# Expert products of a mixture-of-experts layer with 96 resting columns in place of 128

## What was changed

The products of the experts name columns 0 to 95 of `xe` and `hT` as the resting operand, and rows 0 to 95 of the PSUM bank as the result. The moving operand is as it was. The memsets of the 32 spare columns of `hT` and the semaphore `zero_set` are removed.

```diff
-        y_left, zero_set = sem("y_left"), sem("zero_set")
+        y_left = sem("y_left")
...
                 gp.dma_start(xn_rows.rearrange("(b p) d -> p b d", p=P), xn).then_inc(xn_out, 16)
-                gp.wait_ge(unit_used, U_MOE + 4 + NBUF)
-                for t in hT_hi + hT_lo:
-                    nc.gpsimd.memset(f32(t[:, :, PLACES:P]), 0.0).then_inc(zero_set, 1)
...
-                        ins = mm3(bank, xe_hi[:, k, :], xe_lo[:, k, :], w_hi[:, buf, w], w_lo[:, buf, w],
-                                  k == 0, k == KD - 1)
+                        ins = mm3(bank[0:PLACES], xe_hi[:, k, 0:PLACES], xe_lo[:, k, 0:PLACES], w_hi[:, buf, w],
+                                  w_lo[:, buf, w], k == 0, k == KD - 1)
...
                 if c == 0:
-                    pe.wait_ge(zero_set, 4)
                     pe.wait_ge(y_scaled, 2 * q + 2)
...
-                        ins = mm3(pb[4 + nn], hT_hi[c % 2][:, t, :], hT_lo[c % 2][:, t, :], w_hi[:, buf, w],
-                                  w_lo[:, buf, w], c == 0 and t == 0, c == LAST and t == 3)
+                        ins = mm3(pb[4 + nn][0:PLACES], hT_hi[c % 2][:, t, 0:PLACES], hT_lo[c % 2][:, t, 0:PLACES],
+                                  w_hi[:, buf, w], w_lo[:, buf, w], c == 0 and t == 0, c == LAST and t == 3)
```

More of the change, by code:

```diff
@@ L2107, in down_last @@
                         pe.wait_ge(split_ready, UPE * q + (U_MOE + n + 1))
-                    ins = mm3(pb[4 + nn], hT_hi[LAST % 2][:, t, :], hT_lo[LAST % 2][:, t, :], w_hi[:, buf, w],
-                              w_lo[:, buf, w], False, t == 3)
+                    ins = mm3(pb[4 + nn][0:PLACES], hT_hi[LAST % 2][:, t, 0:PLACES], hT_lo[LAST % 2][:, t, 0:PLACES],
+                              w_hi[:, buf, w], w_lo[:, buf, w], False, t == 3)
                     if (t, nn) == (3, 0):
@@ L2266, in first_pe @@
                     k, w = 2 * n + kk, slice(kk * 512, kk * 512 + 512)
-                    ins = mm3(pb[0], xe_hi[:, k, :], xe_lo[:, k, :], pre_hi[n][:, w], pre_lo[n][:, w], k == 0,
-                              k == KD - 1)
+                    ins = mm3(pb[0][0:PLACES], xe_hi[:, k, 0:PLACES], xe_lo[:, k, 0:PLACES], pre_hi[n][:, w],
+                              pre_lo[n][:, w], k == 0, k == KD - 1)
                 ins.then_inc(unit_used, 1)
```

## What the kernel has to compute

```python
D_MODEL, SEQ, D_FF, N_EXPERTS, TOP_K = 1024, 256, 3584, 8, 2

def _moe(h, router, w_gate, w_up, w_down):
    ...
    def expert_block(args):
        xb, e = args
        return (jax.nn.silu(xb @ w_gate[e]) * (xb @ w_up[e])) @ w_down[e]

    yg = lax.map(expert_block, (xg, blk_exp)).reshape(cap, D)
    out = jnp.zeros((T, D), h.dtype).at[buf_tok].add((yg * buf_gate[:, None]).astype(h.dtype))
    return out.reshape(B, S, D)
```

## Where the time went without the edit

| | |
|---|---|
| Time, median of three runs | 1515.23 us |
| Span of the profiled execution | 1511.8 us |
| TensorE products (PE), busy | 1497.7 us, 99% of the span |
| TensorE weight loads (PEld), busy | 1234.1 us, 82% |
| VectorE (DVE), busy | 1264.4 us, 84% |
| ScalarE (ACT), busy | 1100.5 us, 73% |
| GpSimd (POOL), busy | 25.8 us, 2% |
| Read from HBM | 447.37 MB |
| Chain of work that ended last | TensorE 93% of the span; lines 320 to 322 (`mm3`) 26%, 25%, 25% |

### One profiled run, no edit

How to read it: one execution, slowest core, us unless ns; L and a number is a source line. 1 busy time by engine, 2 the same in 40 slices (tenths; PEclk the granted TensorE clock), 3 DMA queues, 4 the chain that set the end, 5 groups by cost and what they waited for, 6 DMA issues and landing times.

```text
span 1511.8 us, 22222 instructions
## 1 busy us (share of the span) xinstructions
PE 1497.7 (99%) x7288; PEld 1234.1 (82%) x7288; DVE 1264.4 (84%) x1562; ACT 1100.5 (73%) x1397; POOL 25.8 (2%) x25
## 2 busy tenths in 40 slices
PE   9999999999999999999999999999999999999997
PEld 7778888888877778888888888888888888888886
DVE  5578676766677689999999999999999999999997
ACT  6565555555567767887888888888788888788886
POOL 0000000000000000000000000000000000000000
PEclk9999999999999999999999999999999999999999
DMA  9533364555555369999999999999999999999970
GB/s 343 190 114 133 143 251 169 212 203 196 189 172 181 140 223 401 413 393 398 389 368 391 381 377 378 379 376 375 380 395 366 382 392 361 388 390 360 411 278 30
DMA packets 193512, 454.00 MB, mean 300 GB/s; under 512 B 8208, under 2 KB 12176, under 8 KB 193200
## 3 DMA queue, kind: packets, MB, share of 16 engines
q1 hardware_dynamic: 190848, 443.72, 78.7%
q0 software_dynamic: 2608, 9.57, 2.3%
HBM read 447.37 MB, written 5.90 MB: 300 GB/s over the span
## 4 chain that ended last, share of the span: by engine, by line
PE 93%; DVE 0%; ACT 0%; issue 0%; ACTq 0%
PE bank L320 26%; PE bank L322 25%; PE bank L321 25%; PE bank L1551 6%; PE bank L1554 3%; PE bank L2082 1%; PE bank L392 1%; PE bank L1526 0%; PE bank L1374 0%; PE bank L1365 0%; PE bank L1847 0%; PE bank L378 0%; PE bank L1404 0%; PE bank L1355 0%; PE bank L1528 0%; PE bank L2198 0%
## 5 line engine op out<-in xcount | busy, mean ns | idle before, releaser
L333 DVE TENSOR_TENSOR w_lo<-ring_low,w_hi 128x1024 fp32r<-128x1024 f32 (+2 forms) x442 | 532.1, 1216 | 85.8 <-ACT w_hi L329 58.1
L329 ACT ACTIVATE w_hi<-ring_low 128x1024 fp32r<-128x1024 f32 (+2 forms) x442 | 465.5, 1055 | 131.9 <-PE bank L322 124.7
L333 DVE TENSOR_TENSOR w_lo<-ring,w_hi 128x1024 fp32r<-128x1024 f32 x330 | 397.2, 1222 | 35.2 <-ACT w_hi L329 12.4
L329 ACT ACTIVATE w_hi<-ring 128x1024 fp32r<-128x1024 f32 x328 | 346.5, 1061 | 81.3 <-PE bank L322 81.3
L320 PE MATMUL bank<-w_hi,xe_hi 128*128 128x512 f32 x888 | 350.4, 395 | 0.0
L322 PE MATMUL bank<-w_hi,xe_lo 128*128 128x512 f32 x888 | 346.1, 390 | 0.0
L321 PE MATMUL bank<-w_lo,xe_hi 128*128 128x512 f32 x888 | 345.5, 389 | 0.0
L322 PEld LDWEIGHTS bank<-w_hi,xe_lo 128*128 128x128 f32 x888 | 166.7, 188 | 35.4
L320 PEld LDWEIGHTS bank<-w_hi,xe_hi 128*128 128x128 f32 x888 | 166.8, 188 | 33.4 <-DVE w_lo L333 0.5
L321 PEld LDWEIGHTS bank<-w_lo,xe_hi 128*128 128x128 f32 x888 | 166.9, 188 | 33.0
L320 PE MATMUL bank<-w_hi,hT_hi 128*128 128x512 f32 x448 | 175.8, 392 | 0.0
(11 more groups left out here) (348 smaller groups left out, 1669.7 us busy)
## 6 DMA issues: line engine op xcount, KB each, us to landing
ring<-m_gate_dram SPq DMA_DIRECT2D x72, 1024.0 KB, 6.8
ring_low<-m_down_dram SPq DMA_DIRECT2D x72, 1024.0 KB, 6.6
ring<-m_up_dram SPq DMA_DIRECT2D x56, 1024.0 KB, 7.0
ring_low<-m_up_dram SPq DMA_DIRECT2D x56, 1024.0 KB, 6.7
ring_low<-m_gate_dram SPq DMA_DIRECT2D x40, 1024.0 KB, 6.3
ring<-m_down_dram SPq DMA_DIRECT2D x40, 1024.0 KB, 6.6
ring_low<-f_gate_dram SPq DMA_DIRECT2D x14, 1024.0 KB, 5.5
ring_low<-f_up_dram SPq DMA_DIRECT2D x14, 1024.0 KB, 6.6
```

The costliest lines, as they stand in the source:

```text
L329: nc.scalar.activation(w_hi[:, buf, 0:width], src, ACT.Copy).then_inc(hi_ready, 1)
L333: nc.vector.tensor_tensor(w_lo[:, buf, 0:width], src, f32(w_hi[:, buf, 0:width]), ALU.subtract).then_inc(split_ready, 1)
```

## Forecast, written ahead of the run

TensorE's stream of products was taken to bound the expert stage. The 25 ns won per load become idle time and the 0.8 us of memsets lie far from the end, so the sum is near zero: 1514.5 us, range 1501 to 1519 us.

## Timing with the edit

The kernel now needs 0.61% more time.

The change makes the kernel slower: 1523.42 us median of four runs (1523.2 to 1524.62) against 1515.28 us (1513.42 to 1515.89), a ratio of 1.0061 with a 95% interval of 1.0047 to 1.0076. The profiled span grows from 1511.8 to 1521.7 us.

The account below looks back on a forecast made before the run.

Parts of the forecast that it names:

- What bounds the stage: Expert stage, last 950 us: TensorE's stream of products sets the pace, busy throughout a 100 us stretch, one product per 0.227 us.
- The load at 96 columns, estimated at 163 ns: Expert stage: the weight load shortens from 188 to some 163 ns; the 25 ns won become idle time.
- The zeros and the wait for them: Four memsets on GpSimd, 0.8 us once, far from the end; the wait is passed long before it is read.
- so a load of under 227 ns holds up nothing here: Expert stage: full loads under 256-column products follow 190 ns apart, so loads hidden under 227 ns products delay nothing.
- The rival that made it faster: Expert products: 13 ns above 512 columns shrink by a quarter, 3.3 ns each, 13 us, so 1502 us; chance of faster 0.24.
- The rival that made it slower: Expert products: 96-column load loses a quick form, 10 ns beyond the pitch, 40 us, so 1555 us; chance of slower 0.12.

## Looking back

### Why the prediction was wrong

The forecast was 1514.5 us, that is, no difference (the 0.7 us by which it lies under the median of 1515.23 us before have no term of their own); the kernel took 1523.42 us, 0.6% more. The main cause: products that rest on 96 columns follow each other 230.0 ns apart where those on 128 columns follow each other 226.7 ns apart, from start to start (the pitch). This was measured on TensorE alone, with no other engine, no DMA and no wait beside it (sixty products in 13.80 us against 13.60). In the full kernel the mean is 227.08 ns before and 230.01 ns after, over 3,899 pairs: 11.4 us, of which 1.6 us came back at breaks in the stream, where transposes stand between the products. The span grew by 9.9 us.

- **What bounds the stage.** Said to be TensorE's stream of products. It held: the loss per product went into the span nearly one to one, and ScalarE's wait for TensorE grew from 164.3 to 172.5 us.
- **The load at 96 columns, estimated at 163 ns.** Its record is 162 ns long.
- **The zeros and the wait for them, said to be worth nothing.** With both put back and the products left narrow, the kernel took 1523.52 us, as without.
- **"so a load of under 227 ns holds up nothing here".** This is the step that failed. From a load that stays hidden under the product before it, it concluded that the pitch stays at 227 ns, and so a change of pitch was no term of the sum. The load did stay hidden, the 512 moving columns were unchanged, and the pitch grew by 2.93 ns. It depends on the width of what rests. Nothing that the step was drawn from had a narrower operand resting under 512 moving columns. Its row was also misread: full loads under short products were taken to be 190 ns apart, but 190 ns is the length of one record, and the records overlap. From the timeline of the kernel before:

```profile
545.88 1.73 PEld L2212 LDWEIGHTS bank<-exact_r 128*128 128x128 f32 x14
```

Fourteen full loads fit into 1.73 us, so they start some (1.73 - 0.19) / 13 = 0.118 us apart. The length of a load's record is therefore not how far it keeps the next load away, and the idle time between records (38 ns before, 65 ns after) is no measure of what a shorter load can give to the products.

- **The rival that made it faster**, in which the 13 ns by which the pitch exceeds 512 columns at 2.4 GHz shrink with the width. They grew from 13.4 to 16.7 ns, and at 120 columns, with TensorE alone, to 20.0 ns.
- **The rival that made it slower**, in which the narrow load loses a quick form and outlasts the product that hides it, with 10 ns for each product. The kernel did get slower, but not in this way: the loss is 2.93 ns, and the narrow load is the quicker one. Its record is 162 ns against 188 ns at 128 columns, and 134 ns at 64. Behind the 65 breaks, the next product started 315 ns after the first at 128 columns, and 305, 290 and 285 ns after it at 112, 96 and 64. The Trainium skill, on the page "TensorE: Matmul & The Clock Gate", section "Weight-path perf modes — Fast Weight Load (FWL) and DoubleRow", ties a fast load to exactly 128 weights of a type other than FP32. The load records here show no jump at 128: 174, 182 and 190 ns at 112, 120 and 128 columns, with these float32r operands. Whether some other property of a full-width load sets its pitch apart is not shown; 128 is the only width tried that came to 226.7 ns.

The loss does not go by the column. The full kernel took 1523.16 us with 112 columns and 1523.12 us with 64. With only the second of every three products narrow it took 1528.99 us, more than with all three narrow, and the wide products in that mixture were slow too. With the down products alone narrow, a third of all, it took 1518.40 us: behind their first products, stretches of one width have the pitch of that width.

Why a stream of 128-wide products settles at 226.7 ns and every other width tried at 229 to 233 ns is open. At the granted 2.4 GHz, 226.7 and 230.0 ns are 544 and 552 cycles for 512 columns. The starts in the trace show that the wide stream is nearly even (226 and 227 ns for the most part) and the narrow one is not (in the full kernel 229, 229, 231, 231 in turn; with TensorE alone a cycle of four at 96 columns too, and at 64 columns 224 to 237 in a cycle of six). Since this holds with all other engines idle, the cause lies inside TensorE, in its reading of operands or in its writing of results; which of them it is, no run shows. Load, product and rows of the result could not be varied apart, since all three get their width from the same operand.

### What to carry to other kernels

In a stream of float32r products with 512 moving columns, where the weight load is hidden under the product, fewer resting columns bought nothing, and each such product cost 3 ns more: fill the operand up to 128 columns, and keep one width through a stretch. A narrower operand paid only behind a break, by 25 ns each time. Judge a stream of products by the distance from start to start over many of them: the engine's busy share (99% before and after) and the 0.39 us of a record in the timeline hide a change of this size. And before a record's length is used as the time that an instruction keeps the next one away, look whether the records overlap.

### What the runs showed of the hardware

- The distance between 512-column products is not monotone in the resting width: 226.7 ns at 128, 233.3 at 120, 228.9 at 112, 230.0 at 96 and 64, 231.7 at 32, and 231.1 for 128, 96, 128 in turn. It is the same to 0.1 ns whether ScalarE and VectorE stand still or stream through SBUF.
- The Trainium skill, on the page "TensorE: Matmul & The Clock Gate", section "Back-to-back issue gap", puts the warm gap of an isolated product at N / 2.4 + 2.5 ns, by which an estimate for 512 columns is 215.8 ns, and that of a sustained stream of loads and products at about 131 ns. No stream of load and product came to either here: the best was 226.7 ns, and the measurement decides.
- The record of a load of a float32r operand was 109, 135, 162, 174, 182 and 190 ns long at 32, 64, 96, 112, 120 and 128 columns: some 0.84 ns a column, (190 - 109) / 96, on top of 82 ns. Loads of 128 columns start as little as some 120 ns apart, with their records overlapping.
- At 128 resting columns the pitch is some 13 to 14 ns above the moving columns at 2.4 GHz (an estimate) whether 256, 384 or 512 columns move: 120, 174 and 227 ns. These rows of the kernel before, five products apart, show 256 and 384:

```profile
405.19 0.28 PE L320 MATMUL bank<-w_hi,xT_both 128*128 128x256 f32 x1
...
405.79 0.28 PE L322 MATMUL bank<-w_hi,xT_both 128*128 128x256 f32 x1
...
16.18 0.33 PE L320 MATMUL bank<-w_hi,xT_both 128*128 128x384 f32 x1
...
17.05 0.33 PE L322 MATMUL bank<-w_hi,xT_both 128*128 128x384 f32 x1
```

- A stream of 128-wide products does not start at its settled pitch: behind the transposes the second to seventh distances average 230.6 ns, behind a narrow stretch the first three average 230.2 ns, and then 227 ns holds.
